# A decoder layer with 32 experts on one core: the experts' weights in loads of 2 MB with 16 KB rows in place of loads of 1 MB with 8 KB rows

## The diff under test

The host stacks w1 and w3 into one array `w13`, in which each load's 2 MB lie together as 128 rows of 16 KB (a quarter of w1 beside the same quarter of w3), and lays w2 out in the same way, two of its four pieces in a row. Each load fills two adjacent slots of the ring. A load waits until both of its slots are used, and its one semaphore is that of its first slot; TensorE waits on it once, ahead of the first of the two. In the head of the kernel a load waits for the later of the two dense blocks in its slots. The matmuls and their order, the ring's size, and all other loads are the same.

```diff
+LOADS = [(0, 2), (2, 2), (4, 2), (6, 2), (8, 2), (10, 2)]
+LOADS_IT = [(x * FILLS_X + k, n) for x in range(QUAD) for k, n in LOADS]
+LOADS_AT = [[k for k, _n in LOADS_IT if k % RING == pos] for pos in range(RING)]
...
-            def fill_expert(e, k, turns=None):
+            def load_expert(e, k, n, turns=None):
+
                 x, part = divmod(k, FILLS_X)
                 if part < 8:
-                    src = (w1, w3)[part % 2][e + x][:, (part // 2) * SLOT:(part // 2 + 1) * SLOT]
+                    src = w13[e + x, part // n]
                 else:
-                    src = w2[e + x, part - 8]
+                    src = w2[e + x, (part - 8) // n]
                 if turns is not None:
-                    sp.wait_ge(ring_used, turns + (k + 1))
+                    sp.wait_ge(ring_used, turns + (k + n))
                 elif k >= RING:
-                    sp.wait_ge(ring_used, k + 1)
-                sp.dma_start(slots(k), src).then_inc(slot_loaded[k % RING], 16)
+                    sp.wait_ge(ring_used, k + n)
+                sp.dma_start(slots(k, n), src).then_inc(slot_loaded[k % RING], 16)
...
-            for k in range(8, 12):
-                block_done(sp, N_HEAD - 12 + k)
-                fill_expert(0, k)
-            for k in range(12, FILLS_IT):
-                fill_expert(0, k)
+            for k, many in LOADS_IT:
+                if 8 <= k < 12:
+                    block_done(sp, N_HEAD - 12 + k + many - 1)
+                if k >= 8:
+                    load_expert(0, k, many)
             with sp.Fori(1, BLOCKS) as b:
-                for k in range(FILLS_IT):
-                    fill_expert(b * QUAD, k, b * FILLS_IT)
+                for k, many in LOADS_IT:
+                    load_expert(b * QUAD, k, many, b * FILLS_IT)
...
-            def slot_here(fill, turns):
-                pos = fill % RING
-                pe.wait_ge(slot_loaded[pos], turns + (fill_landed(pos) + 16 * (fill // RING)))
+                def slot_here(fill):
+                    if any(fill == k for k, _n in LOADS_IT):
+                        fill_landed(pe, fill, it)
...
-                    slot_here(fill, turns)
-                    slot_here(fill + 1, turns)
+                    slot_here(fill)
...
-    a = {n: np.ascontiguousarray(inputs[n]) for n in ("w1", "w3", "rel_bias")}
-    a["w2"] = np.ascontiguousarray(inputs["w2"][0].reshape(EXPERTS, JT, P, P, KT).transpose(0, 1, 2, 4, 3))\
-        .reshape(EXPERTS, JT, P, D)
+    quarters = LOADS[0][1] // 2
+    w13 = np.stack([inputs[n][0].reshape(EXPERTS, P, 4 // quarters, quarters, SLOT) for n in ("w1", "w3")], axis=4)
+    a["w13"] = np.ascontiguousarray(w13.transpose(0, 2, 1, 3, 4, 5)).reshape(EXPERTS, 4 // quarters, P, -1)
+    rows = LOADS[-1][1]
+    w2 = inputs["w2"][0].reshape(EXPERTS, JT // rows, rows, P, P, KT)
+    a["w2"] = np.ascontiguousarray(w2.transpose(0, 1, 3, 2, 5, 4)).reshape(EXPERTS, JT // rows, P, rows * D)
```

More of the change, by code:

```diff
@@ L56 @@
 REL = 3 * P
+LOADS = [(0, 2), (2, 2), (4, 2), (6, 2), (8, 2), (10, 2)]
+assert all(sum(n for _k, n in LOADS[:i]) == k for i, (k, n) in enumerate(LOADS)) and sum(LOADS[-1]) == FILLS_X
+LOADS_IT = [(x * FILLS_X + k, n) for x in range(QUAD) for k, n in LOADS]
+LOADS_AT = [[k for k, _n in LOADS_IT if k % RING == pos] for pos in range(RING)]
 C_ID, C_BEFORE, C_ONES, C_SLOT = (i * P for i in range(4))
@@ L431, in layer @@
         out_stored = sem("out_stored")
-        w1, w3 = (A[n][0].rearrange("e (p t) f -> e p (t f)", t=KT) for n in ("w1", "w3"))
-        w2 = A["w2"]
+        w13, w2 = A["w13"], A["w2"]
         def dense_block(n):
@@ L446, in dense_loaded, with fill_landed @@
             else:
-                eng.wait_ge(slot_loaded[4 + s],
-                            turns + 16 * (fills_before(s, 0, N_HEAD) + fills_before(s, N_HEAD, n) + 1))
-        def fill_landed(pos):
+                of_experts = 16 * len(LOADS_AT[4 + s])
+                eng.wait_ge(slot_loaded[4 + s], (turns * of_experts if of_experts else 0)
+                            + 16 * (fills_before(s, 0, N_HEAD) + fills_before(s, N_HEAD, n) + 1))
+        def fill_landed(eng, fill, it):
+            pos = fill % RING
             head = fills_before(pos - 4, 0, N_HEAD) if 4 <= pos < 12 else 0
-            return 16 * (head + 1)
+            eng.wait_ge(slot_loaded[pos], it * (16 * len(LOADS_AT[pos])) + 16 * (head + LOADS_AT[pos].index(fill) + 1))
         def block_done(eng, n):
@@ L508, in _ @@
                     block_done(sp, N_PROJ - 1)
-                    for k in range(4):
-                        fill_expert(0, k)
+                    for k, many in LOADS_IT:
+                        if k < 4:
+                            load_expert(0, k, many)
                     sp.wait_ge(y_ready, HEADS)
@@ L517, in _ @@
                 if n == NARROW + 4:
-                    for k in range(4, 8):
-                        block_done(sp, NARROW - 8 + k)
-                        fill_expert(0, k)
-            for k in range(8, 12):
-                block_done(sp, N_HEAD - 12 + k)
-                fill_expert(0, k)
-            for k in range(12, FILLS_IT):
-                fill_expert(0, k)
+                    for k, many in LOADS_IT:
+                        if 4 <= k < 8:
+                            block_done(sp, NARROW - 8 + k + many - 1)
+                            load_expert(0, k, many)
+            for k, many in LOADS_IT:
+                if 8 <= k < 12:
+                    block_done(sp, N_HEAD - 12 + k + many - 1)
+                if k >= 8:
+                    load_expert(0, k, many)
             with sp.Fori(1, BLOCKS) as b:
-                for k in range(FILLS_IT):
-                    fill_expert(b * QUAD, k, b * FILLS_IT)
+                for k, many in LOADS_IT:
+                    load_expert(b * QUAD, k, many, b * FILLS_IT)
             sp.wait_ge(rounds_known, 1)
@@ L534, in _ @@
                     with sp.Fori(0, BLOCKS) as b:
-                        for k in range(FILLS_IT):
-                            fill_expert(b * QUAD, k, (r + b) * FILLS_IT)
+                        for k, many in LOADS_IT:
+                            load_expert(b * QUAD, k, many, (r + b) * FILLS_IT)
             for j in range(KT):
@@ L750, in _ @@
                 four_experts(it, False)
-            turns = rounds * (BLOCKS * FILLS_IT)
+            turns = rounds * BLOCKS
             def split_h(i):
@@ L1394, in ple_pair @@
                 last.then_inc(ple_filled, 1)
-            def slot_here(fill, turns):
-                pos = fill % RING
-                pe.wait_ge(slot_loaded[pos], turns + (fill_landed(pos) + 16 * (fill // RING)))
             def four_experts(it, first):
-                turns = it * FILLS_IT
+                def slot_here(fill):
+                    if any(fill == k for k, _n in LOADS_IT):
+                        fill_landed(pe, fill, it)
                 def gather(i):
@@ L1545, in lay_out @@
 def lay_out(inputs):
-    a = {n: np.ascontiguousarray(inputs[n]) for n in ("w1", "w3", "rel_bias")}
-    a["w2"] = np.ascontiguousarray(inputs["w2"][0].reshape(EXPERTS, JT, P, P, KT).transpose(0, 1, 2, 4, 3))\
-        .reshape(EXPERTS, JT, P, D)
+    a = {n: np.ascontiguousarray(inputs[n]) for n in ("rel_bias",)}
+    quarters = LOADS[0][1] // 2
[4 more added lines that the diff above has]
+    a["w2"] = np.ascontiguousarray(w2.transpose(0, 1, 3, 2, 5, 4)).reshape(EXPERTS, JT // rows, P, rows * D)
     a["xT"] = np.ascontiguousarray(inputs["x"][0].reshape(S, P, KT).transpose(1, 2, 0)).reshape(P, KT * S)
```

## The program it belongs to

```python
def hier_moe(v, w_group, w_expert, w1, w3, w2):
    ...                                    # each token: its group, two experts of it, a gate
    def expert_block(args):
        toks, e = args
        xb = xf[toks]
        hdn = jax.nn.silu(xb @ w1[e]) * (xb @ w3[e])     # w1, w3: 32 x 2048 x 512
        return hdn @ w2[e]                                # w2: 32 x 512 x 2048
...
h = x + attention(...) @ w_out
h = h + hier_moe(rms_norm(h, g_ffn), ...)
h = h + sigmoid(rms_norm(h, g_ple) @ w_ple_gate) * (p @ w_ple_proj)
return rms_norm(h, g_final)
```

## The kernel as it stood

| | us |
|---|---|
| median of 3 runs (lowest to highest) | 1438.45 (1436.14 to 1439.81) |
| the profiled execution, its own time | 1437.85 |
| its span in the profile | 1436.1 |
| TensorE matmul busy | 1107.1 (77%) |
| VectorE busy | 483.3 (34%) |
| ScalarE busy | 287.4 (20%) |
| bytes moved | 491.69 MB in 70549 packets |

### One profiled run, no edit

One profiled execution on the slowest core, in us unless ns is written; L12 is line 12 of the kernel. 1 busy time (PEld: TensorE's weight loads), 2 busy tenths in 40 slices (PEclk: granted clock), 3 DMA queues, 4 the chain that ended last, 5 costly groups with the idle time before them and its releaser, 6 DMA issues.

```text
span 1436.1 us, 23569 instructions
## 1 busy us (share of the span) xinstructions
PE 1107.1 (77%) x9906; PEld 791.0 (55%) x9906; DVE 483.3 (34%) x822; ACT 287.4 (20%) x480; POOL 89.2 (6%) x85
## 2 busy tenths in 40 slices
PE   8999999999996775676586576567658657656996
PEld 7999999999853431342252243134225224223996
DVE  7766665444330311220131031122113103112874
ACT  6445454333110000000000000000000000002561
POOL 3100000044200000000000000000000000000011
PEclk8999999999998898797798888879779879888998
DMA  9744544566699999999999999999999999999521
GB/s 359 296 158 159 180 158 165 194 254 233 249 392 421 421 421 421 421 423 421 422 421 422 422 422 422 421 422 422 422 422 422 422 421 423 421 423 421 211 87 59
DMA packets 70549, 491.69 MB, mean 342 GB/s; under 512 B 7979, under 2 KB 10171, under 8 KB 11740
## 3 DMA queue, kind: packets, MB, share of 16 engines
q1 hardware_dynamic: 69724, 488.78, 83.9%
q0 software_dynamic: 768, 2.10, 0.5%
HBM read 488.72 MB, written 5.27 MB: 344 GB/s over the span
## 4 chain that ended last, share of the span: by engine, by line
PE 50%; DMA 40%; SPq 4%; DVE 3%; issue 2%; ACT 1%; DVEq 0%; POOL 0%; POOLq 0%; ACTq 0%
DMA ring_y<-in_w 21%; DMA ring_u<-in_w 11%; DMA ring_a<-in_w 7%; PE bank L1420 7%; PE bank L1486 6%; PE bank L1218 5%; PE bank L1220 5%; PE bank L1219 5%; PE bank L1472 5%; SPq L503 4%; PE bank L1458 3%; PE bank L1409 3%; PE bank L1291 2%; PE bank L1292 2%; PE bank L1293 2%
## 5 line engine op out<-in xcount | busy, mean ns | idle before, releaser
L1420 PE MATMUL bank<-ring_a,tokT 128*32 128x256 f32 x2048 | 162.8, 475 | 116.2 <-DMA ring_a<-in_w 116.2
L1420 PEld LDWEIGHTS bank<-ring_a,tokT 128*32 128x32 f32 x2048 | 83.0, 131 | 197.4 <-issue 177.2
L1218 PE MATMUL bank<-uhi,whi 128*128 128x256 f32 x608 | 175.1, 288 | 0.0
L1220 PE MATMUL bank<-uhi,wlo 128*128 128x256 f32 x608 | 172.0, 283 | 0.0
L1219 PE MATMUL bank<-ulo,whi 128*128 128x256 f32 x608 | 171.9, 283 | 0.0
L810 DVE TENSOR_TENSOR wlo<-ring_a,whi 128x2048 fp32r<-128x2048 f32 x71 | 167.5, 2368 | 10.3 <-ACT whi L636 10.1
L1090 DVE TENSOR_SCALAR work<-work 128x128 f32<-128x128 f32 x32 | 7.3, 227 | 445.8 <-ACT work L734 445.8
L636 ACT CAST whi<-ring_a 128x2048 fp32r<-128x2048 f32 x71 | 134.9, 1906 | 68.9 <-DMA ring_a<-in_w_out 39.9
L734 ACT ACTIVATE work<-bank 128x128 f32<-128x128 f32 x32 | 8.9, 277 | 615.6 <-PE bank L1420 615.6
L1219 PEld LDWEIGHTS bank<-ulo,whi 128*128 128x128 f32 x608 | 116.5, 192 | 0.0
L1218 PEld LDWEIGHTS bank<-uhi,whi 128*128 128x128 f32 x608 | 116.5, 192 | 0.0
(11 more groups left out here) (202 smaller groups left out, 1432.1 us busy)
## 6 DMA issues: line engine op xcount, KB each, us to landing
ring_a<-in_w SPq DMA_DIRECT2D x192, 1024.0 KB, 26.5
ring_u<-in_w SPq DMA_DIRECT2D x96, 1024.0 KB, 26.0
ring_y<-in_w SPq DMA_DIRECT2D x96, 1024.0 KB, 26.9
ring_a<-in_w_in SPq DMA_DIRECT2D x40, 1024.0 KB, 4.9
ring_a<-in_w_out SPq DMA_DIRECT2D x16, 1024.0 KB, 4.8
ring_a<-in_w_gate SPq DMA_DIRECT2D x16, 1024.0 KB, 13.8
bias_rows<-bias_row SPq DMA_DIRECT2D x1, 3072.0 KB, 15.0
h<-in_xT SPq DMA_DIRECT2D x2, 1024.0 KB, 7.3
```

The source lines that it names most:

```text
L1218: mm(o, hi[:, k, :], uhi[:, k, :], start=k == 0, stop=False)
L1220: last = mm(o, lo[:, k, :], uhi[:, k, :], start=False, stop=k == KT - 1)
L1420: last = mm(bank[x % 2][SLOTS * j:SLOTS * (j + 1), 0:2 * P] .rearrange("p (m f) -> p m f", m=2), tokT[:, 4 * quarter + k, SLOTS * x:SLOTS ...
```

## A guess before measuring

The prediction took the DMA engines in the experts' stage as the bound: 1438.5 - 9 (rate 422 to 426 GB/s) + 1.5 (small terms) = 1431 us, with a range of 1418 to 1443.

## Measured

New time over old: 0.9915, so faster.

| | before | after |
|---|---|---|
| median of 6 runs, us (lowest to highest) | 1439.18 (1436.14 to 1439.81) | 1426.95 (1425.08 to 1427.63) |
| the profiled execution, its own time | 1437.85 | 1427.15 |
| its span in the profile | 1436.1 | 1425.5 |
| packets of the DMA engines | 70549 | 42899 |

The ratio of after to before is 0.9915, with a 95% interval of 0.9903 to 0.9928: 12.2 us less.

What follows compares the result with a forecast made beforehand.

Steps and rivals of the forecast that it cites:

- What bounds the kernel: Experts' stage: DMA engines, busy without a gap at 422 GB/s, set the time; 402.7 MB take 954 us.
- The likely new rate: Experts' stage: sustained 426 GB/s in place of 422, so 945 us in place of 954, 9 less.
- a fixed part of 10 ns: Weight packets in the experts' stage: 10 ns saved per 16 KB would be 1.6%, or 15 us; not shown by the trace.
- The small terms: Head and end of the experts' stage: small losses against the gain, 1.5 us added in the sum.
- the end: End of the experts' stage: last two w2 pieces land together, one more to multiply behind the last landing, about 1 us.
- The moved piece: Head: later-starting slot pairs put up to 1 MB, 2.5 us, behind 381.78 us, most of it absorbed by idle engines.
- The idle time that was to take it up: DMA engines at 395 to 400 us, at 333 GB/s: idle time absorbs most of up to 2.5 us.
- The way to a slower kernel: Ring in the experts' stage: engines stand still 2.5 us in each of eight turns, about 1458 us; chance of slower 0.11.

## Review

### Why the prediction was right, and which size was off

**What bounds the kernel.** The prediction said that the 16 DMA engines set the time in the experts' stage. That held. They were full before and after, and TensorE, busy for two thirds of it, waited for weights in both. The bytes are the same, so in the stage only the rate could move the time, and a little at its two ends.

**The main cause.** The kernel is 12.2 us faster (1439.18 to 1426.95) because each packet that a DMA engine moves costs about 9.4 ns beside its bytes, and rows of 16 KB need half as many packets. Four row lengths, with the steady rate of each and the time of a packet worked out from it as 16 x bytes / rate, show it (each kernel was timed beside the kernel before, whose median was 1438.5 to 1439.35 us there):

| row | steady rate, GB/s | ns a packet | 9.4 + 37.65 a KB | median, us |
|---|---|---|---|---|
| 4 KB (2 MB loads) | 409.7 | 160.0 | 160.0 | 1465.85 |
| 8 KB (1 MB loads, before) | 422 | 310.6 | 310.6 | 1439.18 |
| 8 KB (2 MB loads) | 422 | 310.6 | 310.6 | 1439.62 |
| 16 KB (2 MB loads, the change) | 428.5 | 611.8 | 611.8 | 1426.95 |
| 32 KB (4 MB loads) | 431.5 | 1215 | 1214 | 1426.50 |

The rows of 8 and 16 KB fixed the two constants; those of 4 and 32 KB were forecast from them, and came out at 160.0 and 1215 ns. (Steady rates between two whole numbers are means of the windows of the stage, so a packet's time is known to about 1 in 1000 and the fixed part to about 1 ns.) Larger loads with unchanged rows brought nothing: the ratio to the kernel before was 0.9998 (0.9988 to 1.0008). So neither the number of loads, nor their completions, nor the fewer waits, nor the contiguous place in HBM has a share in the gain that can be measured. In all these kernels a row of the weights is one packet, so the runs don't tell whether the fixed part belongs to the packet itself or to the start of a new row in HBM or in the SBUF.

The constant 37.65 ns a KB is 16 x 1024 B / 37.65 ns = 435 GB/s for rows without end. The Trainium skill (DMA: Bandwidth & Descriptors, section Where 436 GB/s comes from) has a ceiling of 435.2 GB/s for the 16 ports of the SBUF, and the four rates here run toward it. The same page (section Why small descriptors are slow (HBM only)) puts a fixed cost of about 3 cycles on a packet, by estimate 3.5 ns at the 850 MHz that the page uses; the packets here show 9.4 ns, and the measurement decides.

**The step that was off.** The likely new rate was taken from a stretch of 5 us in which the kernel before moved 426 GB/s, for 9 us of gain; a fixed part of 10 ns and 15 us of gain stood beside it as a possibility that the trace didn't show. The measured fixed part was 9.4 ns, the rate 428.5 GB/s, and in the stage, from the first refill to the last four pieces of w2, the time fell by 14.6 us, where the prediction had 9. The short stretch was no measure of a steady rate: with the change the same five microseconds read 421 and the five before them 437, around a steady 428.5, and with rows of 32 KB they read 451, around 431.5. So the mechanism was named rightly, a fixed part of each packet, but the number wasn't taken from it, and that 426 came within 3 GB/s of the new rate was luck.

**The small terms.** The prediction allowed 1.5 us: 0.5 for one piece of weight that moves to the back of the head's queue and is mostly taken up by idle time of the engines, and 1 us at the end. In the traced pair the end is nearly as said, 0.7 us: TensorE waits for the last two pieces of w2 together. The moved piece was mis-sized. The first refill came 2.4 us later, and the engines had moved one piece more by then (6.2 MB from 381 us on in place of 5.1), so what was left to move behind the refill was the same and nearly nothing had been taken up. The idle time that was to take it up, 333 GB/s in five microseconds, is only 1 us by its own figures, of the piece's 2.5. A further 0.9 us comes from the last norm, whose small matmuls ran at half the clock for longer; the prediction had no such term, and whether the change has a part in it isn't shown.

TensorE's clock stood at 0.50 of full speed (1.2 GHz) for 6 us ahead of this refill, where the kernel before had 1.00, and 16 and 32 matmuls took 3.03 and 3.64 us in place of 2.02 and 1.93. That made the refill late, but as the engines had the moved piece to work on, it cost at most the 0.7 us for which they then stood idle.

The medians differ by 12.2 us and the two traced executions by 10.7, because the one of the kernel before was 1.3 us faster than its median. How much the moved piece costs in the median is open. The kernel with loads of 2 MB and rows of 8 KB has the same two ends, and its median was 0.3 us over that of the kernel before (1.7 less to 1.2 more), not 2.4 + 0.7 = 3.1. The kernel with only w1 and w3 in long rows shows how that can be: it keeps the old order of loads, TensorE's clock fell in the same place, and its engines stood idle for 3 of the 5 us from 395 to 400 us, a gap that the moved piece would have filled. Whether the kernel before has such a gap in its untraced runs isn't shown.

**The way to a slower kernel.** Refills in pairs were feared to leave the ring short by one piece in each turn, 20 us in all. The ring never ran short: the DMA share is 1.01 in every window from 420 to 1300 us, and with pairs but old rows the time was that of the kernel before.

### What to carry to other kernels

When the DMA engines are full and nothing but the rate can move, work out the time of one packet from the steady rate and ask what share of it isn't bytes: here 9.4 ns, which is 3% of an 8 KB row, 1.5% of a 16 KB row and 0.8% of a 32 KB row. Let the host lay the data out for the longest row that the buffers take, but count what a larger load moves behind the point where the stage starts: at 32 KB the rate rose again by 3 GB/s, and the time stayed within half a microsecond, because more had to be moved behind the start and TensorE had four pieces of weight in place of two to multiply behind the last landing. Lengthen the rows, and leave each load whole over its 128 partitions: split in two halves of 64, the same rows took the kernel from 1427 to 1865 us and more.

### What the runs showed of the hardware that wasn't expected

With the 16 KB rows kept and each 2 MB load issued as two, for partitions 0 to 63 and 64 to 127, the engines were full and moved 222 GB/s, about half; the rate climbed through 244, 326 and 341 GB/s in the course of the same stage, and the kernel took 1865 to 2261 us. The Trainium skill (DMA: Bandwidth & Descriptors, section The descriptor swizzle) says that a load of 128 partitions is written through one set of ports for partitions 0 to 63 and another for 64 to 127. By that rule a load of one half uses half of the ports, and as the halves alternate in each engine's queue, all engines would crowd on the same half until they drift apart; the half rate at the start and the slow climb fit it, but no run here took the ports apart, and this cause is argued, not shown.

TensorE's granted clock fell to 0.50 at the start of the experts in some of the traced kernels and not in others: for 6 us with the change, with 2 MB loads of 8 KB rows and with only w1 and w3 in long rows, for 3 us with 4 KB rows, and not at all in the kernel before and with 32 KB rows. In the five microseconds from 385 us on TensorE was busy for 3.24, 3.41, 3.24 and 3.24 us where it fell, and for 3.44 and 3.24 where it didn't, so that doesn't tell them apart. What the same fall costs depends on what the DMA engines have queued: at most 0.7 us with the change, about 3 us where nothing was left in the queue.
